# The z tiles of the first projection moved between the parts of the state-space units

## What was changed

The projection loop of PE and ACT stops at the 28 convolved tiles. The 16 z tiles are called inside the SSD loop, Z_BEFORE[u] of them before ssd_first(u + 1) and Z_AFTER[u] behind it, in PSUM banks 6 and 7 in turn, and ACT evacuates them as plain copies. Silu of z is applied in place later, in two batches of eight tiles: before the SSD output is gated, and before the last GDN output is copied. The small steps of DVE and PE move in among the convolved tiles (4, 8, 20, 24). The SSD scratch moves out of the weight ring, which now holds live weights, into the space of the padded inputs, xn and the second half of cat; the turned B tile moves from bank 6 to bank 2; the initial states are turned one unit earlier, in banks 0 and 1. The two final states get a staging buffer each.

```diff
-AT_SMALL, AT_DECAY, AT_QUERY, AT_KEY = CONV_TILES + 1, CONV_TILES + 4, CONV_TILES + 7, CONV_TILES + 10
+AT_SMALL, AT_DECAY, AT_QUERY, AT_KEY = 4, 8, 20, 24
+Z_BEFORE, Z_AFTER = [2, 1, 1, 2, 1, 2], [1, 2, 2, 1, 1, 0]
...
-        s_stage = at(STAGE, 8, P)
+        s_stage = [at(STAGE, 8, P), at(STAGE - 1024, 8, P)]
...
+        EG2, Cs2 = [[take(cur, ARENA, 8, P) for _ in range(2)] for _ in range(2)]
+        s_load = take(cur, ARENA, 8, P)
+        W82 = [xn[:, q, :].rearrange("p (a b) -> p a b", a=8) for q in range(2)]
+        Dm = xn[:, 2, :].rearrange("p (a b) -> p a b", a=8)
+        HT = [cat[:, 8:16, :].rearrange("p a b -> p (a b)")[:, 1024 * q:1024 * (q + 1)].rearrange("p (a b) -> p a b", a=2)
+              for q in range(2)]
...
# ACT
-            for t in range(CONV_TILES + Z_TILES):
+            def conv_silu(u):
+
+                act.wait_ge(S["conv_out"], u + 1)
+                nc.scalar.activation(XC[:, u, :], cvt[:, u % 2, :], ACT.Silu,
+                                     bias=vec[:, V_BIAS + u:V_BIAS + u + 1]).then_inc(S["conv_act"], 1)
+
+            for t in range(CONV_TILES):
...
-                    nc.scalar.activation(Z[:, t - CONV_TILES, :], ps[:, b, 0:TOK], ACT.Silu
-                                         ).then_inc(S["proj_evac"], 1)
...
+            conv_silu(CONV_TILES - 2)
+            conv_silu(CONV_TILES - 1)
+            z_next = [CONV_TILES]
+
+            def z_evac(n):
+
+                for t in range(z_next[0], z_next[0] + n):
+                    act.wait_ge(S["proj_ps"], t + 1)
+                    nc.scalar.activation(Z[:, t - CONV_TILES, :], ps[:, 6 + t % 2, 0:TOK], ACT.Copy
+                                         ).then_inc(S["proj_evac"], 1)
+                z_next[0] += n
...
+            ssd_exps(0)
+            for u in range(2 * TILES):
+                z_evac(Z_BEFORE[u])
+                if u + 1 < 2 * TILES:
+                    ssd_exps(u + 1)
+                z_evac(Z_AFTER[u])
+            act.wait_ge(S["proj_evac"], CONV_TILES + Z_TILES)
+            nc.scalar.activation(Z[:, 0:8, :], Z[:, 0:8, :], ACT.Silu).then_inc(S["z_act"], 1)
...
             gdn_p(2, 4)
+            nc.scalar.activation(Z[:, 8:16, :], Z[:, 8:16, :], ACT.Silu).then_inc(S["z_act"], 1)
             gdn_out(2)
...
# DVE
+                if t == AT_SMALL:
+                    steps()
+                elif t == AT_DECAY + 1:
+                    running_decay()
+                elif t == AT_QUERY + 1:
+                    unit_length(0)
+                elif t == AT_KEY + 1:
+                    unit_length(1)
...
             for n in range(2):
-                if n:
-                    dve.wait_ge(S["states_out"], 48)
...
+            dve.wait_ge(S["z_act"], 1)
             tt(cat[:, 0:8, :], cat[:, 0:8, :], Z[:, 0:8, :], ALU.mult).then_inc(S["yg_ready"], 1)
...
# PE
-            project(CONV_TILES + Z_TILES, 0, 0, small_steps)
-
-            pe.wait_ge(S["proj_evac"], CONV_TILES + Z_TILES)
-            pe.wait_ge(S["nrm_done"], 2)
+            project(CONV_TILES, 0, 0, small_steps)
+            z_next = [CONV_TILES]
+
+            def project_z(n):
+
+                project(z_next[0] + n, 0, 0, lambda t: None, z_next[0], (6, 7))
+                z_next[0] += n
+
+            def ssd_states_in():
+
+                pe.wait_ge(S["state_in"], 16)
+                pe.wait_ge(S["ssd_exp"], 10)
+                pe.wait_ge(S["ssd_diff"], 8)
+                for c in range(2):
+                    for j in range(4):
+                        t_ = nc.tensor.transpose(bank(c, 4, P)[:, j, :], s_load[:, 4 * c + j, :], ident)
+                    t_.then_inc(S["st_T"], 1)
+
+            pe.wait_ge(S["proj_evac"], CONV_TILES)
+            pe.wait_ge(S["conv_act"], XBC_TILES)
+            pe.wait_ge(S["rs_done"], 2)
...
+                if u == 3:
+                    ssd_states_in()
+                project_z(Z_BEFORE[u])
                 if u + 1 < 2 * TILES:
                     ssd_first(u + 1)
+                project_z(Z_AFTER[u])
                 pe.wait_ge(S["ssd_w"], u + 1)
...
             pe.wait_ge(S["ssd_upd"], 2 * TILES)
+            pe.wait_ge(S["proj_evac"], CONV_TILES + Z_TILES)
...
             pe.wait_ge(S["ssd_final"], 2)
+            pe.wait_ge(S["nrm_done"], 2)
```

More of the change, by code:

```diff
@@ L159, in build @@
         STAGE = RING - 1024
-        s_stage = at(STAGE, 8, P)
[L162 to L169, removed]
-        cur = [in_pad]
-        Dm, EG, W8, Cs = [take(cur, ARENA, 8, P) for _ in range(4)]
-        W82, Cs2, EG2 = [W8, at(ssd_more, 8, P)], [Cs, at(ssd_more + 1024, 8, P)], [EG, at(ssd_more + 2048, 8, P)]
+        s_stage = [at(STAGE, 8, P), at(STAGE - 1024, 8, P)]
+        cur = [in_pad]
+        Xdt2, Xtl2 = [[take(cur, ARENA, 8, 64) for _ in range(2)] for _ in range(2)]
+        Btok2, BCm = [take(cur, ARENA, P) for _ in range(2)], take(cur, ARENA, P)
+        EG2, Cs2 = [[take(cur, ARENA, 8, P) for _ in range(2)] for _ in range(2)]
[4 more added lines that the diff above has]
+              for q in range(2)]
         tail, dec, ecum, nbe, dec_b = [take(cur, ARENA, 8) for _ in range(5)]
@@ L321, in build @@
                      "proj_ps proj_evac conv_out conv_act small_ps small_evac sp_exp1 sp_pos sp_ln g_ready "
-                     "ea_ready cum_ps cum_ready pool_step ssd_in ssd_diff ssd_exp ssd_w ssd_y ssd_upd st_T st_Tevac "
+                     "ea_ready cum_ps cum_ready pool_step ssd_in ssd_diff ssd_exp ssd_w ssd_y ssd_upd st_T st_Tevac z_act "
                      "state_in ssd_final yg_ready sq2_done nrm_ps nrm_done gdn_in gdn_diff gdn_exp gdn_mats "
@@ L375, in _ @@
             load_ring(ins["wA"], AB_GROUPS, 0, 0, small_loads)
-            sp.wait_ge(S["proj_ps"], AB_GROUPS * 4)
+            sp.wait_ge(S["conv_new_ready"], 2)
             sp.dma_start(s_load, ins["st_ssd"].rearrange("(c q) n -> q c n", q=P)).then_inc(S["state_in"], 16)
-            sp.wait_ge(S["conv_new_ready"], 2)
             for j in range(2):
@@ L383, in _ @@
                 sp.wait_ge(S["ssd_final"], n + 1)
-                sp.dma_start(outs[name].rearrange("(c q) n -> q c n", q=P), s_stage).then_inc(S["states_out"], 16)
+                sp.dma_start(outs[name].rearrange("(c q) n -> q c n", q=P), s_stage[n]).then_inc(S["states_out"], 16)
             sp.wait_ge(S["ssd_final"], 2)
@@ L635, in _ @@
             squares(0)
-            for t in range(CONV_TILES + Z_TILES):
+            def conv_silu(u):
[3 more added lines that the diff above has]
+            for t in range(CONV_TILES):
                 b = t % 4
                 act.wait_ge(S["proj_ps"], t + 1)
-                if t < CONV_TILES:
-                    nc.scalar.activation(xpad[:, t, TAPS:TAPS + SEQ], ps[:, b, 0:SEQ], ACT.Copy)
-                    nc.scalar.activation(xpad[:, t, SEQ + 2 * TAPS:XP], ps[:, b, SEQ:TOK], ACT.Copy
-                                         ).then_inc(S["proj_evac"], 1)
-                else:
-                    nc.scalar.activation(Z[:, t - CONV_TILES, :], ps[:, b, 0:TOK], ACT.Silu
[L646 to L651, removed]
+                nc.scalar.activation(xpad[:, t, TAPS:TAPS + SEQ], ps[:, b, 0:SEQ], ACT.Copy)
+                nc.scalar.activation(xpad[:, t, SEQ + 2 * TAPS:XP], ps[:, b, SEQ:TOK], ACT.Copy
+                                     ).then_inc(S["proj_evac"], 1)
+                if t >= 2:
+                    conv_silu(t - 2)
                 if t == AT_SMALL:
@@ L659, in _ @@
                     nc.scalar.activation(spx[:, 3], spx[:, 2], ACT.Ln).then_inc(S["sp_ln"], 1)
-                if t == AT_DECAY:
-                    act.wait_ge(S["conv_act"], CONV_TILES)
+                if t == AT_QUERY - 2:
+                    act.wait_ge(S["conv_act"], 16)
                     act.wait_ge(S["xnT_ps"], 6)
@@ L666, in _ @@
                     inv_root(rsq, ps[:, 4:8, 0:XW], float(P), con[:, C_EPSQ:C_EPSQ + 1], "rs_done")
+                if t == AT_KEY - 2:
+                    act.wait_ge(S["conv_act"], 20)
                     nc.scalar.activation(sq4, XC[:, 16:20, :], ACT.Square).then_inc(S["sq2_done"], 1)
@@ L671, in _, with ssd_exps @@
                     inv_root(rsq, ps[:, 4:8, 0:XW], 1.0, eps, "rs_done")
-            for u in range(2 * TILES):
-                i = u // 2
-                L = LEN[i]
+            conv_silu(CONV_TILES - 2)
[5 more added lines that the diff above has]
+                    nc.scalar.activation(Z[:, t - CONV_TILES, :], ps[:, 6 + t % 2, 0:TOK], ACT.Copy
+                                         ).then_inc(S["proj_evac"], 1)
+                z_next[0] += n
+            def ssd_exps(u):
+                L = LEN[u // 2]
                 GB = bank(0, 8, P, n=2)
                 act.wait_ge(S["ssd_in"], u + 1)
+                if u == 0:
+                    act.wait_ge(S["conv_new_ready"], 2)
                 if u >= 2:
@@ L914, in _, with steps, running_decay, unit_length @@
             norm(0)
+            s24 = sc[:, :, 0:SCAL]
```

(66 more changed lines are left out.)

## The program it belongs to

```
def ab_mixer(u, s_ssd0, conv_ssd0, s_gdn0, conv_gdn0, w, j, block):
    z_s, xbc, dt_raw, qkv, z_g, b_raw, a_raw = split_cols(u @ w['w_in_ab'][j], [...])
    xbc, conv_ssd = causal_dwconv(xbc, conv_ssd0, w['ssd_conv_w'][j], w['ssd_conv_b'][j])
    xs, bm, cm = split_cols(jax.nn.silu(xbc), [...])
    dt = jax.nn.softplus(dt_raw + w['ssd_dt_bias'][j])
    a = -jnp.exp(w['ssd_a_log'][j]) * dt
    y, s_ssd = scan_blocks(ssd_block, s_ssd0, (xs, dt, a, bm, cm), block)
    y = (y + w['ssd_d'][j][:, None] * xs).reshape(bsz, l, SSD_INNER) * jax.nn.silu(z_s)
    y = rms_norm(y.reshape(...), w['ssd_norm'][j].reshape(...)).reshape(bsz, l, SSD_INNER)
    qkv, conv_gdn = causal_dwconv(qkv, conv_gdn0, w['gdn_conv_w'][j])
    q, k, v = split_cols(jax.nn.silu(qkv), [...])
    q = l2_normalize(q) * (GDN_K_DIM ** -0.5);  k = l2_normalize(k)
    beta = jax.nn.sigmoid(b_raw)
    g = -jnp.exp(w['gdn_a_log'][j]) * jax.nn.softplus(a_raw + w['gdn_dt_bias'][j])
    o, s_gdn = scan_blocks(gdn_block, s_gdn0, (q, k, v, beta, g), block)
    o = rms_norm(o, w['gdn_norm'][j]) * jax.nn.silu(z_g)
    mix = jnp.concatenate([y, o], axis=-1) @ w['w_out_ab'][j]

def ssd_block(h, inp):
    x, dt, a, bm, cm = inp
    cum = jnp.cumsum(a, axis=1)
    decay = exp(where(causal, cum[t] - cum[s], -inf))
    w_ts = (c_t . b_s) * decay * dt
    y = w_ts @ x + (c @ h) * exp(cum)
    h_new = h * exp(cum[-1]) + b^T (exp(cum[-1] - cum) * dt * x)
```

## Where the time went without the edit

| | |
|---|---|
| median of 3 runs | 1825.26 us (1821.4 to 1825.61) |
| profiled execution: time, span | 1824.76 us, 1823.0 us |
| PE busy | 1272.8 us (70%) |
| PE weight load (PEld) busy | 848.9 us (47%) |
| DVE busy | 452.6 us (25%) |
| ACT busy | 363.3 us (20%) |
| mean granted PE clock | 0.837 |
| memory traffic | 473.23 MB, mean 260 GB/s |

### Its profile

The page is one execution under the profiler, slowest core; times in us unless marked ns, Lnnn a source line. Parts: engine busy times, 40 slices in busy tenths (PEclk is TensorE's granted clock), DMA queues, the critical chain, the costliest instruction groups (busy, mean ns, idle before and its releaser), DMA issues.

```text
span 1823.0 us, 26719 instructions
## 1 busy us (share of the span) xinstructions
PE 1272.8 (70%) x12028; PEld 848.9 (47%) x12028; DVE 452.6 (25%) x819; ACT 363.3 (20%) x751; POOL 64.5 (4%) x69
## 2 busy tenths in 40 slices
PE   6999776777956665566565599997656655565664
PEld 5778656665444332333233377785433323332332
DVE  3541454331042110111011217722331101110111
ACT  2224302101111111111111223343111111111112
POOL 0000002210000000000000001100000000000000
PEclk9999967665977887888788899997769878888887
DMA  6331001003467999999999432020869999999993
GB/s 244 139 136 49 14 1 37 3 13 150 185 250 278 421 421 420 421 419 421 421 421 421 196 119 97 16 104 23 336 273 421 420 421 421 420 420 421 421 421 149
DMA packets 72540, 473.23 MB, mean 260 GB/s; under 512 B 5600, under 2 KB 15072, under 8 KB 53600
## 3 DMA queue, kind: packets, MB, share of 16 engines
q1 hardware_dynamic: 70112, 466.68, 63.0%
q0 software_dynamic: 2304, 4.72, 0.8%
HBM read 468.28 MB, written 6.77 MB: 261 GB/s over the span
## 4 chain that ended last, share of the span: by engine, by line
PE 36%; DMA 29%; DVE 6%; SPq 5%; issue 3%; ACT 2%; DVEq 0%; ACTq 0%; POOLq 0%
DMA arena<-in_wu 24%; PE ps L1846 9%; PE ps L1455 6%; SPq L413 5%; PE ps L1796 5%; PE ps L1875 4%; DMA arena<-in_wg 4%; DVE arena L878 2%; PE ps L1865 2%; PE ps L1952 1%; DVE h L878 1%; DVE uT L878 1%; PE ps L1443 1%; PE ps L1812 1%; PE ps L1801 1%
## 5 line engine op out<-in xcount | busy, mean ns | idle before, releaser
L1455 PE MATMUL ps<-uT,arena 128*128 128x288 f32 x1216 | 303.3, 411 | 0.8 <-DVE uT L878 0.8
L1846 PE MATMUL ps<-arena,xn 128*32 128x256 f32 x2048 | 165.5, 492 | 156.1 <-issue 116.7
L1455 PEld LDWEIGHTS ps<-uT,arena 128*128 128x128 f32 x1216 | 232.7, 193 | 64.2 <-DVE uT L878 1.0
L1846 PE MATMUL ps<-arena,uT 128*32 128x256 f32 x2048 | 165.1, 491 | 121.0 <-issue 84.8
L878 DVE TENSOR_TENSOR uT<-uT,ps 64x256 f32<-64x256 f32 (+2 forms) x88 | 36.1, 421 | 762.3 <-ACT uT L784 676.4
L1846 PEld LDWEIGHTS ps<-arena,xn 128*32 128x32 f32 x2048 | 93.2, 140 | 230.7 <-issue 214.7
L1846 PEld LDWEIGHTS ps<-arena,uT 128*32 128x32 f32 x2048 | 91.8, 140 | 194.1 <-issue 177.7
L1865 PE MATMUL ps<-arena,uT 128*32 128x256 f32 x2048 | 125.1, 385 | 21.6 <-issue 19.4
L793 ACT ACTIVATE xn<-ps 32x256 f32<-32x256 f32 x256 | 95.8, 374 | 199.6 <-PE ps L1865 106.9
L784 ACT ACTIVATE uT<-ps 64x256 f32<-64x256 f32 x64 | 24.0, 375 | 494.1 <-PE ps L1846 494.1
L1875 PE MATMUL ps<-xn,uT 128*128 128x512 f32 (+1 forms) x192 | 93.0, 609 | 18.9 <-DVE h L878 15.6
(11 more groups left out here) (308 smaller groups left out, 1187.2 us busy)
## 6 DMA issues: line engine op xcount, KB each, us to landing
arena<-in_wg SPq DMA_DIRECT2D x64, 2048.0 KB, 34.3
arena<-in_wu SPq DMA_DIRECT2D x64, 2048.0 KB, 31.0
arena<-in_wd SPq DMA_DIRECT2D x64, 2048.0 KB, 34.7
arena<-in_wA SPq DMA_DIRECT2D x11, 2048.0 KB, 8.4
arena<-in_wC SPq DMA_DIRECT2D x8, 2048.0 KB, 8.5
arena<-in_w_out_ab SPq DMA_DIRECT2D x4, 2048.0 KB, 10.2
arena<-in_w_out_c SPq DMA_DIRECT2D x2, 2048.0 KB, 11.6
xn_rows<-xn SPq DMA_DIRECT2D x4, 512.0 KB, 15.3
```

The source lines that it names most:

```text
L1455: m_ = MM(ps[:, t % 4, 0:TOK], ring[s][:, k, (t % 4) * P:(t % 4 + 1) * P], uT[:, k, :], start=(k == 0), stop=(k == KD - 1))
L1846: m_ = MM(ps[SLOTS * g:SLOTS * (g + 1), 2 + n % 2, 0:H2], x[:, k, SLOTS * q:SLOTS * (q + 1)], w[s][:, k, H2 * (g % 2):H2 * (g % 2 + 1)], s ...
```

## Expected

The prediction took PE to bound the projection and DVE the SSD units; with z tiles in PE's waits, the SSD stage goes from 80 to 39 + 9 = 48 us, 32 us off, giving 1793 us, range 1782 to 1808 us.

## Timing with the edit

Faster: a run takes 1.6% less time than it did.

The changed kernel takes 1795.7 us (median, 1792.5 to 1796.47) against 1824.77 us for the one before, measured together: a ratio of 0.9841, interval 0.9823 to 0.9859. That is 29.1 us faster and inside the predicted range, 2.7 us above the predicted 1793. The profiled execution took 1792.5 us, span 1790.7 us.

The account below looks back on a forecast made before the run.

Parts of the forecast that it names:

- The old kernel is limited by TensorE (PE) in the projection and by VectorE (DVE) in the four large units: Projection and SSD units: PE-bound at 3.89 us a tile, then PE waits for DVE, busy 19.04 of 20 us.
- 18 us were forecast: Four large SSD units, changed kernel: about 18 us of PE work each against about 9 us of DVE work.
- The SSD stage shrinks from 80 to 48 us without the z tiles: SSD stage: 39 us of matmuls plus 9 us uncovered make 48 us instead of 80, 32 us off the chain.
- 39 us for the SSD matmuls: SSD stage: matmul busy time times clock, 42 us, less about 3 us of the last z tile, at full clock.
- 9 us for what stays uncovered: SSD stage: the start, small stalls of the two z banks and the serial end, together about 9 us.
- 3 us were taken off for the last z tile: SSD matmul sum: about 3 us of the 42 us counted as the last z tile, leaving 39 us.
- the last 1.7 us that were added: SSD matmul sum: the last of the terms 11.5 + 10.0 + 12.5 + 6.3 + 1.7 = 42 us.
- PE stays busy, so its clock stays near 1.0: SSD units: PE sets the pace and, staying busy, is expected to keep its clock near 1.0.
- The small steps fit between the convolutions at no cost: Convolved tiles: the small steps fit between convolutions, where DVE needs about 2 of 3.89 us a tile.
- All of it is carried to the end: Stages after SSD: they only start earlier, so all of the 32 us saved reaches the end.
- The strongest way to a slower kernel: SSD stage: stalls drop the clock to 0.50, 62 + 39 us of PE work take 202 us; about 1890 us, slower 0.03.

## Afterwards

### Why the prediction was right

The kernel became 29.1 us faster (1824.77 to 1795.7 us, ratio 0.9841, interval 0.9823 to 0.9859), where 32 us were forecast. The main cause: in the six state-space (SSD) units TensorE waited 26.7 us, almost all of it for VectorE, and the 16 z tiles of the projection, which nobody needed yet, were run in a stretch of their own ahead of them. Laid into the units, they take those waits down to 5.0 us. With everything of the change kept but the z tiles run in one piece, the kernel took 1816.74 us, so 21 of the 29 us hang on where the z tiles stand.

- *The old kernel is limited by TensorE (PE) in the projection and by VectorE (DVE) in the four large units.* Right. Unused matmuls laid into the same waits of the old kernel raised the clock in the large units from 0.87 to 0.96 and shortened them by only 0.8 of 40.6 us; in 220 to 240 us DVE was busy 19.02 of 20 us there and 19.04 us without them. In the changed kernel PE sets the pace: a large unit with its z tiles takes 15.4 us, where 18 us were forecast, and DVE has about 9 us of work in it.
- *The SSD stage shrinks from 80 to 48 us without the z tiles.* Near. It went from 80.35 us to 111.50 us with 16 tiles of 3.89 us in it, which is 49.3 us without them. The forecast put 39 us for the SSD matmuls, at full clock, and 9 us for what stays uncovered. Idle time was 4.9 us, 4 us less than that; the matmuls took 44.4 us, 5 us more, since the clock was lower in the two small units (granted 0.89) and in the serial end, where the final states are turned and copied (0.50). That the two misses cancel is luck. The 39 us themselves agree with the old stage, 53.69 us busy at 0.73, although 3 us were taken off for the last z tile, which has only 1.2 us in that window, and the last 1.7 us that were added belong to the GDN stage behind it.
- *PE stays busy, so its clock stays near 1.0.* Half right. It was 1.00 over the large units, but 0.67 in 208 to 212 us and 0.69 in 232 to 236 us, with PE busy in every microsecond; both came right behind parts of a small unit, with many matmuls of 32 columns. One z tile there took 5.84 us and a pair 9.72 us, against 3.89 us each.
- *The small steps fit between the convolutions at no cost.* This term was put at nothing. They caused no wait, but in the profiled run the clock fell to 0.50 (1.2 GHz) while the last of the 24 small matmuls ran and stayed there to about 50 us, and the convolved tiles ended 3.1 us later than the sum had them. The changed kernel run once more kept 1.00 there and began the SSD units 5.2 us earlier, about 2 us of which lie ahead of the small matmuls. So it is a cost that is there in some runs. Nor does it come with moving the steps: the old kernel with unused matmuls in its waits, where the small matmuls stand at their old place, lost 1.7 us behind them in the same way.
- *All of it is carried to the end.* Right. GDN, the output projection and the router all start 28.0 us earlier, and from the first to the last down projection of the MoE six of eight traces, changed or not, take 1228.5 to 1228.9 us.
- *The strongest way to a slower kernel: the clock falls to 0.50 through the stage (1890 us).* It did not happen: the mean over the stage was 0.93. The Trainium skill, "TensorE: Matmul & The Clock Gate", Part 1, ties the lower level to an engine that has been idle. The traces agree for the stretches with gaps (0.61 in the small units before); the falls with PE busy throughout (0.67 and 0.69 above) do not fit it: absence of idle time alone did not keep the clock up here.

How much of the gain is the clock? The SSD stage is 31.1 us shorter once the z tiles are taken off. PE's idle time, 26.7 before and 4.9 us now, gives 21.8 us of that; the busy time of its SSD matmuls, at a mean clock of 0.73 before and 0.93 now, gives 9.3 us. About 3 us of the latter are lost again at the convolved tiles ahead, which leaves 6.1 us. The higher clock is worth this only because PE now sets the pace; unused matmuls in the old kernel raised it too and gained nothing (1826.34 us). Two kernels with two z tiles each among the small units tell idle time and clock apart there: with one tile in each unit they took 31.74 us, with both at the head 36.21 us, of which 3.1 us was idle time and 1.3 us a lower clock.

What the change had beyond need: with nine of the 16 z tiles run in one piece and seven spread, the kernel took 1793.42 us (0.9837, interval 0.9820 to 0.9854), the same within the intervals. Once the waits are covered, a further tile only moves. And what stays of the change with the z tiles in one piece (the 1816.74 us run) is worth about 7.5 us: by the traces about 1.9 us at the second staging buffer, and most of the rest at VectorE's work on unit 0, which now runs under z tiles (TensorE's first wait, 4.4 us, is absent there). Scratch, banks and copies were not tried one by one.

### What to carry to other kernels

Where one engine waits for another in a stage of dependent steps, look upstream for work of the waiting engine whose result is used only later, and add up the waits: that sum is the first estimate of what moving it can save. Here it was 26.7 us; 21.8 us of it went, and the higher clock of the busier engine added some 6 us net. Once the waits are covered, spreading more brought nothing. Put a piece into each wait, the small late ones too; two tiles ahead of two units did less than one in each. Filling waits with useless work to hold the clock up brought nothing where the other engine set the pace.

### What the runs showed of the hardware

- The granted clock fell to 0.50 with PE busy throughout, while the last of 24 matmuls of 32 columns ran, in three traces and not in two others with the same instructions in the same place; it cost about 3 us. In a fourth, with them at another place, it fell right behind them and cost 1.7 us; two more traces with them at a later place had no fall.
- It was 0.67 and 0.69 in two windows of 4 us behind parts of the small units, again with PE busy throughout.
- A float32 projection tile (eight matmuls of 128x128 by 288) took 3.89 us between evacuations, next to others or between SSD matmuls alike (a single one 4.04 us to the end of its last record), and 5.84 us across a fall.
